# A ring of six split weight units in the expert layer, and an attention bias added by VectorE

## The chip, the cores and the metric

The kernel runs on one core of a Trainium2 chip. The metric is the device time of one execution in microseconds, the median of several runs.

## The reference, cut to what matters

Two transformer layers over 256 tokens of width 1024 in float32. The even layer mixes with eight heads of causal block attention beside a state-space branch and has a dense SwiGLU network. The odd layer has sixteen heads of dilated attention and eight SwiGLU experts, two for each token.

```
s = einsum(q, k) * scale + bias_h[:, rel_bucket(dist)]   # both attentions: a bias by distance, then a mask
p = softmax(s);  o = p @ v
...
g, u = split(x @ w_in[e], 2);  y_e = (silu(g) * u) @ w_down[e]    # 8 experts, w_in 1024 x 7168, w_down 3584 x 1024
out = sum over the token's two experts of gate * y_e
```

## The kernel before, in words

**Weight units.** Every large weight passes through SBUF in units of 128 x 2048 float32 (1 MB). SP loads a unit into one of six slots of `raw`. ScalarE copies it, rounded, into `w_hi` (`hi`, line 542), VectorE forms the rest `raw - w_hi` into `w_lo` (`lo`, line 833), and TensorE multiplies three times with them (`mm3`: hi by hi, hi by lo, lo by hi). `w_hi` and `w_lo` have three slots each (`CUT = 3`). TensorE waits in `arrive` for the unit's `lo`, and counts `w_used` when it has done with it. `hi` of unit n waits until unit n-3 is used, and the load of unit n waits for `lo` of unit n-6. Below, "a cut" is one `hi` with its `lo`.

**The order is written out by hand.** Each engine runs its list of instructions in order, so ScalarE and VectorE do cuts and all other work in one fixed sequence. In the expert layer each list keeps two units ahead of TensorE: before an action that follows TensorE's unit m, the cuts up to m+2 are issued.

**An expert** is 42 units: (gate 4, up 4) for each of three blocks of 1024 hidden columns, (2, 2) for the last of 512, and 4, 4, 4, 2 units of `w_down`. TensorE's order is: gate 0, up 0, gate 1, `turn(0)` (eight transposes of the activated block), up 1, down 0, gate 2, `turn(1)`, up 2, down 1, gate 3, `turn(2)`, `turn_slots` (the next expert's rows), up 3, down 2, `turn(3)`, down 3. ScalarE's `silu(n)` reads the gate block from PSUM into `s_w`, VectorE's `gate(n)` multiplies it with the up block into `a_w`, and ScalarE's and VectorE's `turned(n)` split the transposed block for `down(n)`. `outputs` copies the expert before's result out of PSUM, and SP stores it and loads the next rows. The loop runs seven rounds, and the eighth expert stands behind it without the cuts for a next one. All 16 possible runs of 128 rows reduce to eight here.

**Attention.** `logits(g)` on TensorE first multiplies a reversing permutation `rev` with the bias table `F` (float32, 512 columns, which TensorE does in two passes that the profile lists), then adds the products of q and k in the same PSUM bank. VectorE's `maxima(g)` (line 867) reduces the bank, ScalarE's `exps` follow, and TensorE transposes (`turn`) and multiplies with v (`values`) one and two steps later. There are 6 groups in the even layer and 12 in the odd one; most steps stand between the units of a projection, and the odd layer's last five stand behind it.

Of the kernel before, what the change touches and what calls it, by code (L numbers as in the profile page):

```python
# [15 lines left out]
P = 128  # L16
SEQ = 256
# [20 lines left out]
CUT = 3  # L38
UNIT = 2048
# [7 lines left out]
C_ID, C_UP, C_ONE, C_SU, C_JROW, C_REV, C_IDX, C_IDX8 = 0, 128, 256, 384, 512, 640, 768, 776  # L47
C_W = 784


def shape_constants():

    c = np.zeros((P, C_W), np.float32)
    i = np.arange(P)
    c[:, C_ID:C_ID + P] = np.eye(P)
    c[:, C_UP:C_UP + P] = i[:, None] <= i[None, :]
    c[:, C_ONE:C_ONE + P] = 1.0
    c[:, C_SU:C_SU + P] = i[:, None] < i[None, :]
    c[:, C_JROW:C_JROW + P] = i[None, :]
    c[:, C_REV:C_REV + P] = i[:, None] + i[None, :] == P - 1  # L60
# [6 lines left out]
    for col in range(2 * SEQ - 1):  # L67
        d = SEQ - 1 - col
# [51 lines left out]
def trunk(nc, x, rel_bias, ln_mix_g, ln_mix_b, ln_ffn_g, ln_ffn_b, even_w_in, even_conv_w,  # L120
# [11 lines left out]
    with ExitStack() as ctx:  # L132
# [17 lines left out]
        arena = sb("arena", [P, 17200])  # L150
# [23 lines left out]

        def area(at, n):
            return arena[:, at:at + n]
# [7 lines left out]
        rev = con[:, C_REV:C_REV + P]  # L184
# [35 lines left out]
        Pm = area(6144, TT * P).rearrange("p (t j) -> p t j", t=TT)  # L220
# [137 lines left out]

        block = ctx.enter_context(nc.Block())
# [3 lines left out]
        def _(sp):  # L363
# [166 lines left out]
        def _(act):  # L530
            unit = Tally()

            def hi():

                n = unit.n
                turn = 16 * (n // RAW + 1)
                for i, k in unit.loops:
                    turn = i * (16 * k // RAW) + turn
                act.wait_ge(raw_in[n % RAW], turn)
                if unit.loops or n >= CUT:  # L540
                    act.wait_ge(w_used, unit.at(CUT - 1))
                act.activation(w_hi[:, n % CUT, :], raw[:, n % RAW, :], ACT.Copy).then_inc(hi_done, 1)  # L542
                unit.up()
# [221 lines left out]
            def silu(n):  # L765
# [4 lines left out]
                act.activation(s_w[:, 0:STEPS[n]].rearrange("p (b s) -> p b s", b=banks), ps[:, 0:banks, :], ACT.Silu).then_inc(s_act, 1)  # L770
# [6 lines left out]
            def cuts(count):  # L777
                for _ in range(count):
                    hi()

            def expert(last=False):
                cuts(2)
                outputs(4)
                cuts(2)
                silu(0)
# [5 lines left out]
                silu(2)  # L791
                cuts(10)
                turned(2)
                silu(3)
                cuts(2)
                act.wait_ge(w_used, unit.at(2))
                gathered()
                cuts(4)
                turned(3)
                if not last:  # L800
                    cuts(2)

            gathered()
            act.wait_ge(rt_dve, 4)
# [10 lines left out]
        def _(dve):  # L815
# [12 lines left out]
            def lo():  # L828

                n = unit.n  # L830
                unit.up()
                dve.wait_ge(hi_done, unit.at())
                dve.tensor_tensor(w_lo[:, n % CUT, :], raw[:, n % RAW, :], w_hi[:, n % CUT, :].bitcast(F32), ALU.subtract).then_inc(lo_done, 1)  # L833
# [25 lines left out]
            def attention(heads, work, first, s_banks, banks):  # L859
                gs = groups(heads)  # L860

                def maxima(g):
                    t, hs = gs[g]
                    dve.wait_ge(s_ps, first + g + 1)
# [406 lines left out]
            def gate(n):  # L1271
                banks = STEPS[n] // 512
                dve.wait_ge(s_act, s_c.up())
                dve.wait_ge(w_used, unit.at(2))
                dve.tensor_tensor(a_w[:, 0:STEPS[n]].rearrange("p (b s) -> p b s", b=banks), s_w[:, 0:STEPS[n]].rearrange("p (b s) -> p b s", b=banks),
                                  ps[:, 2:2 + banks, :], ALU.mult).then_inc(a_dve, 1)
# [7 lines left out]
            def cuts(count):  # L1284
                for _ in range(count):
                    lo()

            gathered()

            def expert(last=False):  # L1290
                cuts(8)
                gate(0)
                cuts(4)
                turned(0)
                cuts(4)
                gate(1)
                cuts(8)
# [6 lines left out]
                cuts(4)  # L1304
                gate(2)
                cuts(6)
                turned(2)
                cuts(2)
                gate(3)
                gathered()  # L1310
                cuts(4)
                turned(3)
                if not last:
                    cuts(2)
# [21 lines left out]
        def _(pe):  # L1336
            unit = Tally()

            def arrive():

                slot = unit.n % CUT
                unit.up()
                pe.wait_ge(lo_done, unit.at())
                return slot
# [32 lines left out]
            def project(n, fresh=None, before=None):  # L1377
# [3 lines left out]
                for half in range(2):  # L1381
                    for j in range(4 if kind in TRANSPOSED else 2):
                        if before:
                            before(2 * n + half, j)
                        if j == 0:
# [7 lines left out]
                            w = [a[:, slot, :].rearrange("p (k n) -> p k n", k=4) for a in (w_hi, w_lo)]  # L1393
# [16 lines left out]
            def attention(heads, first, work, s_banks, t_banks, banks):  # L1410
                F = F_e if heads == EH else F_o
# [11 lines left out]
                def logits(g):  # L1423
# [5 lines left out]
                    mm(o.rearrange("p (h s) -> p h s", h=len(hs)), rev, F[:, hs[0]:hs[0] + len(hs), SEQ - w:SEQ], start=True)  # L1429
                    for m, h in enumerate(hs):  # L1430
                        ins = mm(o[:, m * w:(m + 1) * w], q[:, h, t * P:t * P + P], k[:, h // 2, 0:w])
# [23 lines left out]
            def out_products(m, n, slot, u, t, before=0, last=False):  # L1455


                w = [a[:, slot, :].rearrange("p (k n) -> p k n", k=2) for a in (w_hi, w_lo)]
# [62 lines left out]
            def attention_step(u):  # L1521
# [3 lines left out]
                if s == 0:  # L1525
# [4 lines left out]
                    pe.wait_ge(F_in, 16)  # L1530
# [117 lines left out]
            def ffn_up(fresh=None):  # L1648
# [4 lines left out]
                for bank in (4, 5):  # L1653
                    slot = arrive()
                    w = [a[:, slot, :].rearrange("p (k n) -> p k n", k=KC) for a in (w_hi, w_lo)]
# [9 lines left out]
            def ffn_down(buf, first=False, last=False):  # L1665
                pe.wait_ge(aT_l, t_c.up())
                slot = arrive()
                w = [a[:, slot, :].rearrange("p (k n) -> p k n", k=2) for a in (w_hi, w_lo)]
# [25 lines left out]
            def attention_step(s):  # L1694

                if s == 0:
                    pe.wait_ge(proj_sb, pieces_by[len(EVEN) + 1])
                    pe.wait_ge(F_in, 32)
# [81 lines left out]
            def up(bank, n):  # L1780
                banks = STEPS[n] // 512
                per = UNIT // STEPS[n]
                for u in range(KC // per):
                    slot = arrive()
                    w = [a[:, slot, :].rearrange("p (k n) -> p k n", k=per) for a in (w_hi, w_lo)]
# [13 lines left out]
            def down(n):  # L1799
                pe.wait_ge(aT_l, t_c.up())  # L1800
                for u in range(STEPS[n] // 256):
                    slot = arrive()
                    w = [a[:, slot, :].rearrange("p (k n) -> p k n", k=2) for a in (w_hi, w_lo)]
# [12 lines left out]
            with rounds(pe, n_runs, {unit: 42, xg_c: 2, y_c: 2, t_c: len(STEPS), a_c: len(STEPS)}):  # L1816
# [19 lines left out]
                pe.wait_ge(y_out, y_c.at() * 8)  # L1836
# [27 lines left out]
```

## Time and profile before

| | |
|---|---|
| median of 3 runs | 1643.89 us (1642.78 to 1644.56) |
| the profiled execution | 1645.79 us, span 1644.0 us |
| TensorE busy in the span | 1508.2 us (92%) |
| VectorE, ScalarE busy | 1171.3 us (71%), 984.7 us (60%) |
| expert layer | about 611 to 1615 us of the span, 8 experts |

Times in the rows count from the span's start. In a timeline the first number of a line is the start, the second the duration; what stands in brackets at its end is the idle time of that engine before it and the engine that ended it. Matmuls are pipelined, so the duration of one is longer than the distance to the next.

### The profile page before, as it was taken

What the parts mean: (1) busy time and instruction counts of PE and PEld (TensorE: products, weight loads), DVE (VectorE), ACT (ScalarE), POOL (GpSimd) and SP (SyncE); (2) the same over time, 40 slices, a digit from 0 to 9 for tenths busy, and PEclk for the clock granted to TensorE, in tenths of its full rate; (3) what the DMA queues carried; (4) which work ended last, traced back from release to release, by engine and by line L of the source; (5) the groups of instructions that cost most, each with busy time, mean ns of one, the idle gap of its engine ahead of it and who ended that gap; (6) DMA issues with size and microseconds to landing.
All of it is one profiled execution on the core that took longest, in us unless ns stands there. A gap on an engine that the chain in (4) does not pass through costs nothing.

```text
span 1644.0 us, 20769 instructions
## 1 busy us (share of the span) xinstructions
PE 1508.2 (92%) x7829; PEld 1278.5 (78%) x7829; DVE 1171.3 (71%) x875; ACT 984.7 (60%) x791; POOL 31.9 (2%) x39
## 2 busy tenths in 40 slices
PE   6999929999899979999999999999999999999992
PEld 6898729999788767877877877777777787887881
DVE  3579635544733468878888887887887887887894
ACT  3565414334354437767767667777777777776671
POOL 2000100000000010000000000000000000000000
PEclk9999969999999989999999999999999999999996
DMA  9433475465453239999998998999998998999972
GB/s 320 165 133 105 147 301 205 157 207 172 160 177 124 77 128 352 380 341 347 385 365 322 385 360 325 386 367 337 381 363 319 407 349 323 401 344 342 396 297 89
DMA packets 153031, 462.18 MB, mean 281 GB/s; under 512 B 7423, under 2 KB 30015, under 8 KB 152992
## 3 DMA queue, kind: packets, MB, share of 16 engines
q1 hardware_dynamic: 147200, 440.31, 72.1%
q0 software_dynamic: 5792, 21.34, 3.8%
q8 instruction: 26, 0.43, 0.1%
q14 instruction: 13, 0.11, 0.0%
HBM read 444.77 MB, written 16.84 MB: 281 GB/s over the span
## 4 chain that ended last, share of the span: by engine, by line
issue 62%; PE 27%; DVE 5%; DMA 3%; ACT 1%; POOL 1%; SPq 0%; POOLq 0%; DVEq 0%; ACTq 0%
PE ps L1347 26%; DMA arena<-in_ln_mix_b_dram 2%; DMA raw<-in_even_w_in_dram 1%; DVE stat L902 1%; DVE xn L910 1%; DVE xn L917 1%; DVE w_lo L833 0%; PE ps L1439 0%; DVE xn L930 0%; DVE t_lo L839 0%; DMA arena<-rows_by_slot,rows 0%; ACT arena L577 0%; PE ps L1373 0%; ACT w_hi L542 0%; POOL rows_by_slot L521 0%
## 5 line engine op out<-in xcount | busy, mean ns | idle before, releaser
L833 DVE TENSOR_TENSOR w_lo<-raw,w_hi 128x2048 fp32r<-128x2048 f32 x408 | 925.9, 2290 | 247.3 <-ACT w_hi L542 247.2
L542 ACT ACTIVATE w_hi<-raw 128x2048 fp32r<-128x2048 f32 x408 | 776.6, 1917 | 313.7 <-PE ps L1347 311.1
L1347 PE MATMUL ps<-w_hi,t_hi 128*128 128x512 f32 x1544 | 615.1, 398 | 43.6 <-DVE w_lo L833 20.6
L1347 PE MATMUL ps<-w_lo,t_hi 128*128 128x512 f32 x1544 | 606.9, 393 | 0.0
L1347 PE MATMUL ps<-w_hi,t_lo 128*128 128x512 f32 x1544 | 606.6, 393 | 0.0
L1347 PEld LDWEIGHTS ps<-w_hi,t_hi 128*128 128x128 f32 x1544 | 293.0, 190 | 118.4 <-DVE w_lo L833 51.6
L1347 PEld LDWEIGHTS ps<-w_hi,t_lo 128*128 128x128 f32 x1544 | 292.8, 190 | 62.1
L1347 PEld LDWEIGHTS ps<-w_lo,t_hi 128*128 128x128 f32 x1544 | 293.1, 190 | 58.3
L1347 PE MATMUL ps<-t_hi,w_hi 128*128 128x256 f32 x672 | 194.4, 289 | 6.6 <-DVE w_lo L1040 3.1
L1347 PE MATMUL ps<-t_lo,w_hi 128*128 128x256 f32 x672 | 192.6, 287 | 0.0
L1347 PE MATMUL ps<-t_hi,w_lo 128*128 128x256 f32 x672 | 192.5, 286 | 0.0
L1347 PEld LDWEIGHTS ps<-t_hi,w_hi 128*128 128x128 f32 x672 | 131.5, 196 | 8.6 <-DVE w_lo L1040 3.5
L1347 PEld LDWEIGHTS ps<-t_lo,w_hi 128*128 128x128 f32 x672 | 131.5, 196 | 0.4
L1347 PEld LDWEIGHTS ps<-t_hi,w_lo 128*128 128x128 f32 x672 | 131.3, 195 | 0.0
L1148 DVE TENSOR_TENSOR arena<-arena,ps 128x512 f32<-128x512 f32 x11 | 7.6, 688 | 77.4 <-PE ps L1347 77.4
L775 ACT ACTIVATE t_hi<-ps 128x1024 fp32r<-128x1024 f32 (+1 forms) x32 | 29.4, 920 | 50.1 <-PE ps L1796 50.1
L1347 PEld LDWEIGHTS ps<-arena 128*128 128x128 f32 x352 | 47.5, 192 | 11.4 <-issue 10.0
L1373 PE MATMUL ps<-con,xn 128*128 128x128 f32 x64 | 14.0, 388 | 45.6 <-DVE xn L917 38.0
L1347 PE MATMUL ps<-arena 128*128 128x64 f32 (+2 forms) x352 | 51.7, 288 | 1.0 <-DVE arena L995 1.0
L1373 PEld LDWEIGHTS ps<-con,xn 128*128 128x128 f32 x64 | 11.1, 200 | 48.0 <-DVE xn L917 40.0
L616 ACT ACTIVATE rstd<-rstd 128x1 f32<-128x1 f32 x8 | 1.6, 203 | 74.2 <-DVE rstd L906 74.2
L1281 DVE TENSOR_TENSOR t_lo<-ps,t_hi 128x1024 fp32r<-128x1024 f32 (+1 forms) x32 | 34.9, 1089 | 9.8 <-ACT t_hi L775 9.8
(201 smaller groups left out, 734.8 us busy)
## 6 DMA issues: line engine op xcount, KB each, us to landing
raw<-in_moe_w_in_dram SPq DMA_DIRECT2D x224, 1024.0 KB, 7.0
raw<-in_moe_w_down_dram SPq DMA_DIRECT2D x112, 1024.0 KB, 7.3
raw<-in_ffn_w_in_dram SPq DMA_DIRECT2D x22, 1024.0 KB, 5.3
raw<-in_even_w_in_dram SPq DMA_DIRECT2D x17, 1024.0 KB, 9.5
raw<-in_odd_w_qkv_dram SPq DMA_DIRECT2D x12, 1024.0 KB, 5.0
raw<-in_ffn_w_down_dram SPq DMA_DIRECT2D x11, 1024.0 KB, 4.8
rows_by_slot<-arena POOLq DMA_DIRECT2D x1, 8704.0 KB, 35.6
raw<-in_even_w_out_dram SPq DMA_DIRECT2D x6, 1024.0 KB, 4.8
```

The source lines that it names most:

```text
L542: act.activation(w_hi[:, n % CUT, :], raw[:, n % RAW, :], ACT.Copy).then_inc(hi_done, 1)
L616: act.activation(rstd[:, t, 1:2], rstd[:, t, 0:1], ACT.Sqrt).then_inc(ln_sd, 1)
L775: act.activation(gT_hi[:, 0:STEPS[n]].rearrange("p (b s) -> p b s", b=banks), ps[:, 6:6 + banks, :], ACT.Copy).then_inc(aT_h, 1)
L833: dve.tensor_tensor(w_lo[:, n % CUT, :], raw[:, n % RAW, :], w_hi[:, n % CUT, :].bitcast(F32), ALU.subtract).then_inc(lo_done, 1)
L902: mine(dve.bn_stats(stat[:, t, half, :], xn[:, t, 512 * half:512 * half + 512]))
L910: mine(dve.scalar_tensor_tensor(out=xn[:, t, :], in0=xn[:, t, :], scalar=mv[:, t, 0:1], in1=gb[:, 0, :], op0=ALU.subtract, op1=ALU.mult))
L917: dve.scalar_tensor_tensor(out=xn[:, t, cols], in0=xn[:, t, cols], scalar=rstd[:, t, 2:3], in1=gb[:, 1, cols], op0=ALU.mult, op1=ALU.add). ...
L1148: dve.tensor_tensor(a_sb, s_sb, ps[:, 5, :], ALU.mult).then_inc(a_dve, 1)
L1281: dve.tensor_tensor(gT_lo[:, 0:STEPS[n]].rearrange("p (b s) -> p b s", b=banks), ps[:, 6:6 + banks, :], gT_hi[:, 0:STEPS[n]].rearrange("p ...
L1347: return pe.matmul(o, a, b, start=start, stop=True, skip_group_check=True)
L1373: ins = pe.transpose(ps[:, b, c * SEQ + t * P:c * SEQ + t * P + P], src[:, t, col:col + P], ident)
```

## The change

In the expert layer the ring of split units gets six slots: the three old ones and three whose hi and lo parts lie in a tensor `spare`, which shares its memory with `arena`. The hand-written order of ScalarE and VectorE issues cuts up to four units ahead (`AHEAD`) through `cuts_until`. To free that memory, `s_w` is gone (silu and gate work in place in `a_w`), and `x_slot` and `y_slot` share one place, so SP loads the next rows only when the result is stored, eight loads later in its queue; TensorE's wait for the stored result ahead of `down(3)` is gone. In attention, the matmul with `rev` is gone, the table is built in the other direction, and VectorE adds it, read backwards, to the logits in PSUM. The wait for the table moves from TensorE to VectorE. The constants are 128 columns narrower.

```diff
+CUT_MOE = 6
+AHEAD = 4
-C_ID, C_UP, C_ONE, C_SU, C_JROW, C_REV, C_IDX, C_IDX8 = 0, 128, 256, 384, 512, 640, 768, 776
-C_W = 784
+C_ID, C_UP, C_ONE, C_SU, C_JROW, C_IDX, C_IDX8 = 0, 128, 256, 384, 512, 640, 648
+C_W = 656
...
-        x_slot = area(4096, D)
-        y_slot = area(5120, D)
-        a_w = area(7168, 1024)
-        s_w = area(8192, 1024)
+        x_slot = y_slot = area(15360, D)
+        a_w = area(14336, 1024)
...
+        cut_hi = [w_hi[:, i, :] for i in range(CUT)] + [spare[:, i, :] for i in range(3)]
+        cut_lo = [w_lo[:, i, :] for i in range(CUT)] + [spare[:, i, :] for i in range(3, 6)]
+
+        def cut_slot(n):
+
+            return n % (CUT if n < UNITS_MOE else CUT_MOE)
+
+        def cuts_until(cut, last):
+
+            made = [AHEAD]
+
+            def until(finished):
+                while made[0] < min(finished + AHEAD, 42 if last else 42 + AHEAD):
+                    cut()
+                    made[0] += 1
+                return made[0] - finished
+
+            return until
...
                     sp.dma_start(y_rows, y_slot).then_inc(y_out, 16)
-
-                    x_rows = slots[bass.ds(run * P + P, P), :]
-                    sp.wait_ge(ga_ps, run * 2 + 2)
-                    sp.dma_start(x_slot, x_rows).then_inc(slot_in, 16)
                     up_block(e, 0, 2)
                     up_block(e, FE, 2)
+
+                    x_rows = slots[bass.ds(run * P + P, P), :]
+                    sp.wait_ge(y_out, run * 16 + 16)
+                    sp.dma_start(x_slot, x_rows).then_inc(slot_in, 16)
...
-                if unit.loops or n >= CUT:
-                    act.wait_ge(w_used, unit.at(CUT - 1))
-                act.activation(w_hi[:, n % CUT, :], raw[:, n % RAW, :], ACT.Copy).then_inc(hi_done, 1)
...
+                else:
+                    act.wait_ge(w_used, unit.at(CUT_MOE - 1))
+                act.activation(cut_hi[cut_slot(n)], raw[:, n % RAW, :], ACT.Copy).then_inc(hi_done, 1)
...
+                cuts = cuts_until(hi, last)
+                outputs(cuts(0))
+                silu(0, cuts(4))
+                cuts(12)
                 turned(0)
-                silu(1)
-                cuts(12)
+                silu(1, cuts(12))
+                cuts(24)
                 turned(1)
+                silu(2, cuts(24))
+                cuts(34)
                 turned(2)
-                silu(3)
-                cuts(2)
-                act.wait_ge(w_used, unit.at(2))
+                silu(3, cuts(34))
+                act.wait_ge(w_used, unit.at(cuts(36)))
                 gathered()
-                cuts(4)
+                cuts(40)
                 turned(3)
-                if not last:
-                    cuts(2)
+                cuts(42)
...
+                    if g == 0:
+                        dve.wait_ge(F_in, 16 if heads == EH else 32)
                     dve.wait_ge(s_ps, first + g + 1)
...
-                    mine(dve.tensor_reduce(rmx[:, g % 2, 0:len(hs)], ps[:, s_banks[g % len(s_banks)], :].rearrange("p (h s) -> p h s", h=len(hs)), AX_X, ALU.max))
+                    mine(dve.tensor_tensor(s, s, F[:, hs[0]:hs[0] + len(hs), w - 1::-1], ALU.add))
+                    settle()
+                    mine(dve.tensor_reduce(rmx[:, g % 2, 0:len(hs)], s, AX_X, ALU.max))
...
+                gate(0, cuts(8))
+                cuts(12)
                 turned(0)
-                cuts(4)
-                gate(1)
-                cuts(8)
+                gate(1, cuts(16))
+                cuts(24)
                 turned(1)
...
+                gate(2, cuts(28))
+                cuts(34)
                 turned(2)
-                cuts(2)
-                gate(3)
+                gate(3, cuts(36))
                 gathered()
-                cuts(4)
+                cuts(40)
                 turned(3)
...
-                    mm(o.rearrange("p (h s) -> p h s", h=len(hs)), rev, F[:, hs[0]:hs[0] + len(hs), SEQ - w:SEQ], start=True)
...
-                pe.wait_ge(y_out, y_c.at() * 8)
                 down(3)
```

## Rows read from the trace of the kernel before

**Rows 1.** The page, part 1: busy time, share, instructions.

```profile
PE 1508.2 (92%) x7829; PEld 1278.5 (78%) x7829; DVE 1171.3 (71%) x875; ACT 984.7 (60%) x791; POOL 31.9 (2%) x39
```

**Rows 2.** Windows of one expert each, and the sum of eight.

```profile
864.00:990.00 126.00, 121.32 (x542) 99.26 (x541) 104.50 (x53) 90.89 (x57) 0.00 (x0) 0.99 0.94 357
...
sum 1008.00, PE 966.89 PEld 791.07 DVE 831.12 ACT 720.43 POOL 0.70; mean PE 120.86 PEld 98.88 DVE 103.89 ACT 90.05 POOL 0.09
```

**Rows 3.** Groups of instructions by shape, 740 to 1600 us.

```profile
L542 ACT ACTIVATE w_hi<-raw 128x2048 fp32r<-128x2048 f32 x289 | 549.6, 1918 | 184.6 <-PE ps L1347 184.5
L1347 PE MATMUL ps<-w_hi,t_hi 128*128 128x512 f32 x1155 | 458.8, 397 | 29.5 <-DVE w_lo L833 17.7 <-DVE t_lo L1281 11.8
```

**Rows 4.** Timeline of TensorE in the third expert.

```profile
880.87 0.50 PE L1347 MATMUL ps<-w_hi,t_hi 128*128 128x512 f32 x1 [1.16 <-DVE w_lo L833]
...
897.33 1.03 PE L1796 MATMUL ps<-con,arena 128*128 128x128 f32 x8
...
903.22 0.39 PE L1347 MATMUL ps<-w_lo,t_hi 128*128 128x512 f32 x1
903.45 0.39 PE L1347 MATMUL ps<-w_hi,t_lo 128*128 128x512 f32 x1
904.52 0.50 PE L1347 MATMUL ps<-w_hi,t_hi 128*128 128x512 f32 x1 [0.69 <-DVE w_lo L833]
...
973.94 0.50 PE L1347 MATMUL ps<-w_hi,t_hi 128*128 128x512 f32 x1 [0.18 <-DVE w_lo L833]
...
982.09 0.49 PE L1347 MATMUL ps<-w_hi,t_hi 128*128 128x512 f32 x1 [1.97 <-DVE t_lo L1281]
...
983.60 0.63 PE L1347 MATMUL ps<-w_hi,t_hi 128*128 128x512 f32 x1
984.03 0.63 PE L1347 MATMUL ps<-w_lo,t_hi 128*128 128x512 f32 x1
```

**Rows 5.** Timeline of ScalarE and VectorE at that expert's first silu.

```profile
874.37 1.28 ACT L770 ACT_TABLE_LOAD   x1 [0.86 <-PE ps L1347]
...
878.52 6.70 DVE L833 TENSOR_TENSOR w_lo<-raw,w_hi 128x2048 fp32r<-128x2048 f32 x3 [2.69 <-ACT w_hi L542]
```

**Rows 6.** Timeline of VectorE and ScalarE at that expert's end.

```profile
965.36 4.53 DVE L833 TENSOR_TENSOR w_lo<-raw,w_hi 128x2048 fp32r<-128x2048 f32 x2 [1.06 <-ACT w_hi L542]
...
978.96 2.29 DVE L833 TENSOR_TENSOR w_lo<-raw,w_hi 128x2048 fp32r<-128x2048 f32 x1 [0.67 <-ACT w_hi L542]
980.16 0.60 ACT L775 ACTIVATE t_hi<-ps 128x512 fp32r<-128x512 f32 x1 [1.24 <-PE ps L1796]
981.16 0.68 DVE L1281 TENSOR_TENSOR t_lo<-ps,t_hi 128x512 fp32r<-128x512 f32 x1
```

**Rows 7.** Windows of 9 us (PEclk, DMA share, GB/s last), and a row of the loads.

```profile
882.00:891.00 9.00, 9.00 (x42) 7.43 (x41) 8.35 (x5) 5.57 (x4) 0.00 (x0) 1.00 1.01 350
918.00:927.00 9.00, 9.00 (x41) 7.46 (x40) 7.71 (x4) 6.15 (x4) 0.00 (x0) 1.00 1.02 409
...
raw<-in_moe_w_in_dram SPq DMA_DIRECT2D x224, 1024.0 KB, 7.0
```

**Rows 8.** Attention between projection units of the even layer: TensorE, VectorE.

```profile
74.98 1.02 PE L1347 MATMUL ps<-arena,con 128*128 128x512 f32 x2
75.84 1.03 PE L1347 MATMUL ps<-arena 128*128 128x256 f32 x4
...
85.70 0.69 DVE L867 TENSOR_REDUCE rmx<-ps 128x2 f32<-128x512 f32 x1 [2.31 <-PE ps L1347]
```

**Rows 9.** A row of the page: a float32 product with one operand in PSUM.

```profile
L1148 DVE TENSOR_TENSOR arena<-arena,ps 128x512 f32<-128x512 f32 x11 | 7.6, 688 | 77.4 <-PE ps L1347 77.4
```

**Rows 10.** Timeline behind the odd layer's projection: VectorE, TensorE.

```profile
543.15 0.69 DVE L867 TENSOR_REDUCE rmx<-ps 128x2 f32<-128x512 f32 x1 [3.18 <-PE ps L1347]
546.45 0.47 PE L1347 MATMUL ps<-w_hi,t_hi 128*128 128x512 f32 x1 [1.19 <-DVE t_lo L839]
...
566.62 2.29 DVE L833 TENSOR_TENSOR w_lo<-raw,w_hi 128x2048 fp32r<-128x2048 f32 x1 [2.89 <-ACT w_hi L542]
```

More of the change, by code:

```diff
@@ L66, in shape_constants @@
     hot = np.zeros((BUCKETS + 1, 2, 512), np.float32)
-    for col in range(2 * SEQ - 1):
-        d = SEQ - 1 - col
+    for col in range(P + SEQ - 1):
+        d = col - (P - 1)
         if d < 0:
@@ L173, in trunk @@
         runs = sb("runs", [1, 2], mybir.dt.int32)
+        with nc.sbuf_tensor("arena", [P, 17200], F32) as arena:
+            pass
+        spare = sb("spare", [P, 6, UNIT], F32R)
         def area(at, n):
@@ L183, in trunk @@
         jrow = con[:, C_JROW:C_JROW + P]
-        rev = con[:, C_REV:C_REV + P]
         PADW = SEQ + CONV - 1
@@ L539, in hi @@
                 act.wait_ge(raw_in[n % RAW], turn)
-                if unit.loops or n >= CUT:
-                    act.wait_ge(w_used, unit.at(CUT - 1))
-                act.activation(w_hi[:, n % CUT, :], raw[:, n % RAW, :], ACT.Copy).then_inc(hi_done, 1)
+                if n < UNITS_MOE + CUT - 1:
+                    if unit.loops or n >= CUT:
+                        act.wait_ge(w_used, unit.at(CUT - 1))
+                elif not unit.loops and n < UNITS_MOE + AHEAD:
+                    act.wait_ge(w_used, UNITS_MOE)
+                else:
+                    act.wait_ge(w_used, unit.at(CUT_MOE - 1))
+                act.activation(cut_hi[cut_slot(n)], raw[:, n % RAW, :], ACT.Copy).then_inc(hi_done, 1)
                 unit.up()
@@ L763, in outputs, with silu @@
                     act.activation(y_slot[:, 512 * b:512 * b + 512], ps[:, 4 + b, :], ACT.Copy).then_inc(y_sb, 1)
-            def silu(n):
+            def silu(n, ahead):
                 banks = STEPS[n] // 512
-                act.wait_ge(w_used, unit.at(2))
+                act.wait_ge(w_used, unit.at(ahead))
                 act.wait_ge(a_dve, a_c.at())
                 a_c.up()
-                act.activation(s_w[:, 0:STEPS[n]].rearrange("p (b s) -> p b s", b=banks), ps[:, 0:banks, :], ACT.Silu).then_inc(s_act, 1)
+                act.activation(a_w[:, 0:STEPS[n]].rearrange("p (b s) -> p b s", b=banks), ps[:, 0:banks, :], ACT.Silu).then_inc(s_act, 1)
             def turned(n):
@@ L775, in turned @@
                 act.activation(gT_hi[:, 0:STEPS[n]].rearrange("p (b s) -> p b s", b=banks), ps[:, 6:6 + banks, :], ACT.Copy).then_inc(aT_h, 1)
-            def cuts(count):
-                for _ in range(count):
-                    hi()
             def expert(last=False):
-                cuts(2)
-                outputs(4)
-                cuts(2)
-                silu(0)
-                cuts(8)
+                cuts = cuts_until(hi, last)
+                outputs(cuts(0))
+                silu(0, cuts(4))
+                cuts(12)
                 turned(0)
-                silu(1)
-                cuts(12)
+                silu(1, cuts(12))
+                cuts(24)
                 turned(1)
-                silu(2)
-                cuts(10)
+                silu(2, cuts(24))
+                cuts(34)
                 turned(2)
-                silu(3)
-                cuts(2)
-                act.wait_ge(w_used, unit.at(2))
+                silu(3, cuts(34))
+                act.wait_ge(w_used, unit.at(cuts(36)))
                 gathered()
-                cuts(4)
+                cuts(40)
                 turned(3)
-                if not last:
-                    cuts(2)
+                cuts(42)
             gathered()
+            hi()
+            hi()
             act.wait_ge(rt_dve, 4)
@@ L832, in lo @@
                 dve.wait_ge(hi_done, unit.at())
-                dve.tensor_tensor(w_lo[:, n % CUT, :], raw[:, n % RAW, :], w_hi[:, n % CUT, :].bitcast(F32), ALU.subtract).then_inc(lo_done, 1)
+                slot = cut_slot(n)
+                dve.tensor_tensor(cut_lo[slot], raw[:, n % RAW, :], cut_hi[slot].bitcast(F32), ALU.subtract).then_inc(lo_done, 1)
             def transposed_lo(n):
@@ L1269, in gathered, with gate @@
                                       xg_hi[:, 4 * b:4 * b + 4, :].rearrange("p c j -> p (c j)").bitcast(F32), ALU.subtract).then_inc(xg_l, 1)
-            def gate(n):
+            def gate(n, ahead):
                 banks = STEPS[n] // 512
                 dve.wait_ge(s_act, s_c.up())
-                dve.wait_ge(w_used, unit.at(2))
-                dve.tensor_tensor(a_w[:, 0:STEPS[n]].rearrange("p (b s) -> p b s", b=banks), s_w[:, 0:STEPS[n]].rearrange("p (b s) -> p b s", b=banks),
+                dve.wait_ge(w_used, unit.at(ahead))
+                dve.tensor_tensor(a_w[:, 0:STEPS[n]].rearrange("p (b s) -> p b s", b=banks), a_w[:, 0:STEPS[n]].rearrange("p (b s) -> p b s", b=banks),
                                   ps[:, 2:2 + banks, :], ALU.mult).then_inc(a_dve, 1)
@@ L1282, in turned @@
                                   gT_hi[:, 0:STEPS[n]].rearrange("p (b s) -> p b s", b=banks).bitcast(F32), ALU.subtract).then_inc(aT_l, 1)
-            def cuts(count):
-                for _ in range(count):
-                    lo()
             gathered()
+            lo()
+            lo()
             def expert(last=False):
-                cuts(8)
-                gate(0)
-                cuts(4)
+                cuts = cuts_until(lo, last)
+                gate(0, cuts(8))
+                cuts(12)
                 turned(0)
-                cuts(4)
-                gate(1)
-                cuts(8)
+                gate(1, cuts(16))
+                cuts(24)
                 turned(1)
@@ L1303, in expert @@
                         mine(dve.tensor_scalar(xn[:, t, :], xn[:, t, :], ALPHA, None, ALU.mult))
-                cuts(4)
-                gate(2)
-                cuts(6)
+                gate(2, cuts(28))
+                cuts(34)
                 turned(2)
-                cuts(2)
-                gate(3)
+                gate(3, cuts(36))
                 gathered()
-                cuts(4)
+                cuts(40)
                 turned(3)
-                if not last:
-                    cuts(2)
+                cuts(42)
             all_but_last = dve.value_load(runs[0:1, 1:2], min_val=NE - 1, max_val=RUNS - 1)
@@ L1339, in arrive @@
             def arrive():
-                slot = unit.n % CUT
+                slot = cut_slot(unit.n)
                 unit.up()
@@ L1392, in project @@
                                 slot = arrive()
-                            w = [a[:, slot, :].rearrange("p (k n) -> p k n", k=4) for a in (w_hi, w_lo)]
+                            w = [a[slot].rearrange("p (k n) -> p k n", k=4) for a in (cut_hi, cut_lo)]
                         for k in range(4):
@@ L1455, in out_products @@
             def out_products(m, n, slot, u, t, before=0, last=False):
-                w = [a[:, slot, :].rearrange("p (k n) -> p k n", k=2) for a in (w_hi, w_lo)]
+                w = [a[slot].rearrange("p (k n) -> p k n", k=2) for a in (cut_hi, cut_lo)]
                 toks = slice(t * P, t * P + P)
@@ L1654, in ffn_up @@
                     slot = arrive()
-                    w = [a[:, slot, :].rearrange("p (k n) -> p k n", k=KC) for a in (w_hi, w_lo)]
+                    w = [a[slot].rearrange("p (k n) -> p k n", k=KC) for a in (cut_hi, cut_lo)]
                     for j in range(2):
@@ L1667, in ffn_down @@
                 slot = arrive()
-                w = [a[:, slot, :].rearrange("p (k n) -> p k n", k=2) for a in (w_hi, w_lo)]
+                w = [a[slot].rearrange("p (k n) -> p k n", k=2) for a in (cut_hi, cut_lo)]
                 for t in range(TT):
@@ L1784, in up @@
                     slot = arrive()
-                    w = [a[:, slot, :].rearrange("p (k n) -> p k n", k=per) for a in (w_hi, w_lo)]
+                    w = [a[slot].rearrange("p (k n) -> p k n", k=per) for a in (cut_hi, cut_lo)]
                     for k in range(per):
@@ L1802, in down @@
                     slot = arrive()
-                    w = [a[:, slot, :].rearrange("p (k n) -> p k n", k=2) for a in (w_hi, w_lo)]
+                    w = [a[slot].rearrange("p (k n) -> p k n", k=2) for a in (cut_hi, cut_lo)]
                     for k in range(2):
```

12 lines of the change are left out of this document (5 added, 7 removed).

## The prediction

> **What bounds the kernel now.** I read the page first: TensorE is busy 92% of the span [rows 1], so only its idle time and its own work can pay. Then the windows of one expert each: eight of them hold 1008 us, nearly two thirds of the span, and TensorE is busy for 967 [rows 2]. The 41 us left, plus clock loss, are all that a better order can win there. Next the groups by shape: what TensorE waits for in the experts is VectorE's `w_lo` and, once an expert, the split of the transposed block, `t_lo`; ScalarE's idle time before its cuts is TensorE's doing to within 0.1 of 184.6 us, so it waits for a used slot, never for a load [rows 3]. Last the timeline of one expert, for the places. In a steady stretch matmuls start 0.23 us apart [rows 4], so a unit of 12 takes 2.72 us, and the ring's lead of two units is 5.4 us.
>
> The timeline shows five losses an expert [rows 4], with the same shape in the others. Each is the bracket plus 0.16 us, as the second shows: from 903.45 to 904.52 less one distance of 0.23 is 0.84, and its bracket says 0.69. (a) 880.87: 1.32 us, behind the first silu, where ScalarE loads a table, 1.28 us [rows 5], and the cut behind it comes late: VectorE idles 2.69 us for it [rows 5]. (b) 904.52: 0.84 us, and (c) the same again at 939.05, a place like it, each behind a `turned` and a silu. (d) 973.94: 0.34 us, behind `turned(2)`. (e) 982.09: 2.13 us, for `turned(3)`, which no matmul covers, as `down(3)` follows `turn(3)` directly. Behind (e) the granted clock falls in six of the eight experts: matmuls start 0.43 us apart (983.60 to 984.03) for eight of them, so 8 x 0.2 = 1.6 us more, at 1.2 GHz instead of 2.4.
>
> **The ring.** *Losses (a) to (d).* The cut that is late is the one behind the silu. With four units issued ahead it is the unit that TensorE wants four units later, 4 x 2.72 = 10.9 us. The longest delay is at silu 0: table 1.28 [rows 5], the silu itself (under 1.1), a `hi` of 1.92 [rows 3] and a `lo` of about 2.3 [rows 6], together 6.6 us. At silu 1 and 2 it is `turned` and silu in place of the table, a little less. So 4 us of cover stay, and all four losses go. Nor does VectorE run short over the whole: it is busy 104.5 us in an expert [rows 2], and a round of about 122 leaves it 17. (a) counts 7 times, since the eighth expert stands outside the loop and does not show it: 7 x 1.32 + 8 x (0.84 + 0.84 + 0.34) = 25.4 us.
>
> *Loss (e).* It stays, as nothing stands between `turn(3)` and `down(3)` after the change either. But what stands ahead of `turned(3)` on VectorE must be followed. Before, VectorE idled 0.67 us ahead of its cut at 978.96, waiting for a slot, finished it at 981.25, and `turned(3)` on VectorE began at 981.16 although ScalarE's half was over at 980.76 [rows 6]. After, slots do not hold it up. From 965.36 to 969.9 it makes two cuts [rows 6], then gate(3) and two `gathered`, three products of 512 columns like the row of 0.69 [rows 9], 0.6 apart, to 971.7, then four cuts 2.2 apart, so it is free at 980.5 on the old scale. TensorE gets there 0.34 earlier, as (d) is gone, so ScalarE's half ends at 980.76 - 0.34 = 980.42, and VectorE begins at 980.5, not 981.16: 0.66 earlier, of which (d) was 0.34. The other 0.32 an expert is 2.6 us. VectorE comes free only as ScalarE is done, so any late cut eats it; bounds 0 and 2.6, I take 2.0. *The clock.* I keep six falls in eight; none at all would give 9.6 us, eight would cost 3.2. Both go into the range.
>
> *Loads.* The ring of `raw` still has six slots, so a load has the same time as before from its slot's release to its cut: six units, 16.3 us, less the cut; the median landing takes 7.0 us [rows 7]. Needed are 42 loads and two slot transfers of half a MB, 45.1 MB in 122.4 us = 368 GB/s, against 357 now [rows 2]. Stretches run at 409 GB/s, but others show a full share at 350 [rows 7]. I take no loss; the bound on the other side is below. The next rows' load now stands behind eight more loads on SP and behind the stored result, which was sent 8 x 2.7 = 22 us earlier; `turn_slots` needs the rows some 14 units after that, so neither SP nor TensorE stops. TensorE's dropped wait ended nothing in the trace: 0. Silu and gate in place move the same elements: 0, since silu(n+1) already stood behind `turned(n)` on ScalarE.
>
> Ring: 25.4 + 2.0 = 27.4 us.
>
> **The bias.** The matmul with `rev` takes TensorE 0.86 us, from 74.98 to 75.84 [rows 8], at 18 groups 15.5 us. VectorE gets a float32 sum of 512 columns more. The nearest row, a product of that size, takes 0.69 us [rows 9]; none reads backwards or writes PSUM, so I bound it by 0.69 and twice that, take 0.69, and 0.72 with the gap to the next. In the projections the step is TensorE's: VectorE idles 2.31 us before its `maxima` in the even layer [rows 8], and the new step is 0.86 shorter and its work 0.72 longer, 1.58 < 2.31. At 1.38 us for the add it fits too (0.86 + 1.38 = 2.24). Even layer: 6 x 0.86 = 5.2 us. The odd layer's idle before `maxima` is longer still. Behind the projection two places do not have that cover. At 543.15 TensorE has run into the chain maxima, exps, ScalarE's and VectorE's split, and waits 1.19 us [rows 10]: the add takes the matmul's place in the chain, 0.14 us gained instead of 0.86. In the last group exps are followed on ScalarE by a `hi`, for which VectorE's cut at 566.62 waits [rows 10], and behind this cut stands the division that TensorE needs: again about 0.15. Odd layer: 10 x 0.86 + 0.3 = 8.9 us. With the add at twice the row those two places lose 1.4 us. The narrower constants save 64 KB ahead of the first weights, 0.2 us at 350 GB/s. Bias: 14.3 us.
>
> The Trainium skill (VectorE: DVE Perf Modes, Mode 1× (REGULAR) — the baseline) says that the baseline rate takes float32, odd strides and PSUM operands alike; by it the add costs the row's 0.69 us and the upper bound falls away. No row here shows a backward read.
>
> **Sum.** 27.4 + 14.3 = 41.7 us. The profiled execution took 1645.8 and would take 1604.1; the median is 1.9 lower, so 1602.2 us.
>
> **Rivals.**
>
> *The transfers are the bound.* For it: the DMA engines' share is 1.01 at only 350 GB/s in one window, and the mean is 357 [rows 2, 7]. If 357 were all they give, an expert could not take less than 126 us, the ring would win nothing, and only the bias pays: 1643.9 - 14.3 = 1629.6. Against it: the window at 409 GB/s [rows 7], and no cut waited for a load [rows 3]. A middle case, where slow windows let the lead run out now and then, gives back a third to two thirds of the ring: 1611 to 1621. The Trainium skill (DMA: Bandwidth & Descriptors, Where 436 GB/s comes from) has HBM bind transfers to SBUF at about 358 GB/s a core; by that rule the full rival holds. The 409 GB/s of one window speak against it as a ceiling, its closeness to the mean of 357 for it. Full rival 8%, middle 12%.
>
> *VectorE's cuts stand in front of `turned(3)`* (the other sign). Four cuts now precede it, and it can't overtake them. If they come late, by raw data or by ScalarE's work, TensorE waits uncovered. It turns the total when VectorE reaches it 41.7 / 8 = 5.2 us later than I worked out, more than two cuts of 2.3. At three cuts, 6.9 us an expert, the time is 1602.2 + 55 = 1657. Against it: the slots release these cuts some units earlier than before. 3%.
>
> *The ring does not do what it says,* since some wait still ties ScalarE to the old lead. Then only the bias is left, 1630 again; the waits in the diff allow five units, so 3%.
>
> **How the numbers follow.** My forecast 1602.2 us has 74%; its own range, with the clock (-9.6 to +3.2), loss (e) (-1 to +2) and the add (+1.4), is 1592 to 1609. The middle case has 12%, the full transfer bound and the dead ring together 11%, the slower case 3%. The range of 8 in 10 takes the forecast's and the middle case: 1592 to 1622. A measurement tells about 0.2%, 3.3 us: the cases give faster 97% and slower 3%; of the 97 I move one to no change, for a dead ring whose late cuts also cost what the bias wins.
>
> **What would show it.** In the changed profile the sum of eight expert windows is about 27 us shorter; TensorE's waits for `w_lo` in the experts go from 17.7 us [rows 3] to about 0; the wait for `t_lo` stays, once an expert, near 1.6 instead of 1.97 us; the clock falls behind it in most experts; the DMA rate is near 368 GB/s and still no cut waits for a load; the table load at the silu is still there. In attention a step is 0.86 us shorter and has one more VectorE row of 0.69 us, and the wait at 546.45 [rows 10] grows to about 1.9. I am wrong if ScalarE's idle time is ended by loads (transfers), if the wait for `t_lo` grows, or if the add is far over 0.69 us.

## The result, and the profile after

The changed kernel takes 1603.61 us (median of 4 runs, 1602.68 to 1605.23) against 1644.2 before: a ratio of 0.9756, 95% interval 0.9739 to 0.9773. The forecast was 1602.2. Its profiled execution took 1603.83 us, its span is 1602.0. The total is nearly the forecast, but not by the forecast's terms: several of them were off by 1 to 14 us, with both signs, and nearly cancelled.

The page of the changed kernel, part 1, and the windows of one expert (columns as in [rows 2]):

```profile
PE 1490.3 (93%) x7793; PEld 1267.6 (79%) x7793; DVE 1170.5 (73%) x893; ACT 972.3 (61%) x791; POOL 31.9 (2%) x39
```

```profile
840.80:963.20 122.40, 120.91 (x544) 98.76 (x544) 103.24 (x53) 89.13 (x57) 0.00 (x0) 1.00 0.97 368
```

Where [rows 2] have 121.32 us of TensorE's work in 126, with a granted clock of 0.99, TensorE is now busy 120.91 of 122.4 with a full clock, and the loads run at 368 GB/s. What it waits for in the experts, and what ScalarE's cuts wait for, from the list of waits, 600 to 1530 us (waited in total, times, longest):

```profile
PE ps L1370 <- DVE t_lo L1310: 10.4, 7, 1.5
```

```profile
ACT w_hi L567 <- PE ps L1370: 36.9, 46, 0.8
ACT spare L567 <- PE ps L1370: 35.5, 42, 0.9
...
ACT spare L567 <- DMA raw<-in_moe_w_in_dram: 4.8, 6, 1.3
```

The waits for `w_lo`, 17.7 us in [rows 3], are gone from the list. Only the one for `t_lo` is left. Six cuts waited for a load, which none did before; the lead hid it. Now TensorE's timeline at one expert's end, and further up in two stretches, on `spare` and on `w_hi`:

```profile
882.42 0.39 PE L1370 MATMUL ps<-spare,t_lo 128*128 128x512 f32 x1
882.65 0.63 PE L1370 MATMUL ps<-spare,t_hi 128*128 128x512 f32 x2
883.12 0.39 PE L1370 MATMUL ps<-spare,t_lo 128*128 128x512 f32 x1
...
895.13 0.39 PE L1370 MATMUL ps<-w_hi,t_hi 128*128 128x512 f32 x1
...
895.81 0.39 PE L1370 MATMUL ps<-w_hi,t_hi 128*128 128x512 f32 x1
...
958.62 0.73 PE L1370 MATMUL ps<-spare,t_hi 128*128 128x512 f32 x2 [1.49 <-DVE t_lo L1310]
```

Three matmuls on `spare` take 883.12 - 882.42 = 0.70 us, on `w_hi` and `w_lo` 895.81 - 895.13 = 0.68. That is 3% on half of the units, and nothing in the rows of before told of it. The wait before `down(3)` is 1.49 us instead of 1.97, and no fall of the clock follows it in any of the eight experts. ScalarE and VectorE at the same place:

```profile
951.03 6.69 DVE L854 TENSOR_TENSOR w_lo<-raw,w_hi 128x2048 fp32r<-128x2048 f32 x3
957.17 0.60 ACT L800 ACTIVATE t_hi<-ps 128x512 fp32r<-128x512 f32 x1 [3.09 <-PE ps L1815]
957.80 0.69 DVE L1310 TENSOR_TENSOR t_lo<-ps,t_hi 128x512 fp32r<-128x512 f32 x1
```

VectorE ends its last cut at 957.72 and ScalarE its half of the split at 957.77, so VectorE is ready 0.05 us before it is wanted, where in [rows 6] it came 0.4 late.

Attention, the even layer (TensorE, then VectorE with the new row) and three places in the odd one:

```profile
79.42 1.02 PE L1370 MATMUL ps<-arena 128*128 128x256 f32 x4
```

```profile
80.48 0.70 DVE L894 TENSOR_TENSOR ps<-ps,arena 128x512 f32<-128x512 f32 x1 [0.73 <-PE ps L1370]
81.22 0.69 DVE L896 TENSOR_REDUCE rmx<-ps 128x2 f32<-128x512 f32 x1
```

```profile
483.33 1.13 PE L1370 MATMUL ps<-arena 128*128 128x256 f32 x4 [0.86 <-ACT arena L586]
534.83 0.47 PE L1370 MATMUL ps<-w_hi,t_hi 128*128 128x512 f32 x1 [1.92 <-DVE t_lo L860]
557.00 1.09 PE L1396 MATMUL ps<-con,arena 128*128 128x128 f32 x8 [2.05 <-DVE arena L914]
```

The bias matmul is gone. VectorE still idles before its work in the even layer, 0.73 us instead of 2.31 [rows 8]. Read backwards and written to PSUM, the add takes 0.70 us, about the same as the row next to it. At 534.83 and 557.00 TensorE waits 0.7 and 0.6 us longer than before; the wait of 0.86 at 483.33 is new. Two rows of the kernel before belong to this, TensorE at the place of 557.00 and VectorE ahead of a `maxima` in the odd layer's projection:

```profile
570.56 1.97 PE L1373 MATMUL ps<-con,arena 128*128 128x128 f32 x8 [1.45 <-DVE arena L885]
```

```profile
500.57 0.69 DVE L867 TENSOR_REDUCE rmx<-ps 128x2 f32<-128x512 f32 x1 [0.30 <-PE ps L1347]
```

### The profile page after: what moved, and what is told of

It is laid out like the page before. It is cut to its first block, busy times and chain, and to the rows that moved or that the text cites. A ratio compares the mean times of both kernels' runs of the same rounds, so it can differ in the third digit from the quotient of the medians.

```text
span 1602.0 us, 20722 instructions
## 1 busy us (share of the span) xinstructions
PE 1490.3 (93%) x7793; PEld 1267.6 (79%) x7793; DVE 1170.5 (73%) x893; ACT 972.3 (61%) x791; POOL 31.9 (2%) x39
## 4 chain that ended last, share of the span: by engine, by line
issue 62%; PE 26%; DVE 6%; DMA 3%; ACT 2%; POOL 1%; SPq 0%; POOLq 0%; DVEq 0%; ACTq 0%
PE ps L1370 25%; DMA arena<-in_ln_mix_b_dram 2%; DMA raw<-in_even_w_in_dram 1%; DVE w_lo L854 1%; DVE stat L931 1%; DVE xn L939 1%; DVE xn L946 1%; ACT w_hi L567 0%; DVE xn L959 0%; PE ps L1460 0%; DMA arena<-rows_by_slot,rows 0%; ACT arena L602 0%; DVE t_lo L860 0%; ACT arena L623 0%; POOL rows_by_slot L541 0%
## 5 line engine op out<-in xcount | busy, mean ns | idle before, releaser
L854 DVE TENSOR_TENSOR w_lo<-raw,w_hi 128x2048 fp32r<-128x2048 f32 x240 | 539.9, 2287 | 82.3 <-ACT w_hi L567 82.3
L567 ACT ACTIVATE w_hi<-raw 128x2048 fp32r<-128x2048 f32 x240 | 450.7, 1914 | 128.5 <-PE ps L1370 126.0
L854 DVE TENSOR_TENSOR spare<-raw,spare 128x2048 fp32r<-128x2048 f32 x168 | 378.4, 2288 | 91.2 <-ACT spare L567 91.2
L1370 PE MATMUL ps<-spare,t_hi 128*128 128x512 f32 x1344 | 423.4, 396 | 11.9 <-DVE t_lo L1310 11.9
L1370 PE MATMUL ps<-w_hi,t_hi 128*128 128x512 f32 x872 | 345.7, 396 | 8.1 <-DVE t_lo L860 3.7
L567 ACT ACTIVATE spare<-raw 128x2048 fp32r<-128x2048 f32 x168 | 318.2, 1914 | 43.2 <-PE ps L1370 36.4
L1370 PE MATMUL ps<-w_hi,t_lo 128*128 128x512 f32 x872 | 341.9, 392 | 0.0
L1370 PE MATMUL ps<-w_lo,t_hi 128*128 128x512 f32 x872 | 341.9, 392 | 0.0
L1370 PEld LDWEIGHTS ps<-spare,t_hi 128*128 128x128 f32 x1344 | 250.6, 187 | 73.4 <-DVE w_lo L854 12.1
L1370 PE MATMUL ps<-spare,t_lo 128*128 128x512 f32 x672 | 265.1, 394 | 0.0
L800 ACT ACTIVATE t_hi<-ps 128x1024 fp32r<-128x1024 f32 (+1 forms) x32 | 29.4, 919 | 135.2 <-PE ps L1815 135.2
```

The lines of the kernel that those rows point to most:

```text
L567: act.activation(cut_hi[cut_slot(n)], raw[:, n % RAW, :], ACT.Copy).then_inc(hi_done, 1)
L800: act.activation(gT_hi[:, 0:STEPS[n]].rearrange("p (b s) -> p b s", b=banks), ps[:, 6:6 + banks, :], ACT.Copy).then_inc(aT_h, 1)
L854: dve.tensor_tensor(cut_lo[slot], raw[:, n % RAW, :], cut_hi[slot].bitcast(F32), ALU.subtract).then_inc(lo_done, 1)
L1370: return pe.matmul(o, a, b, start=start, stop=True, skip_group_check=True)
```

## The experiments

Every time below is beside the kernel before, at 1643.6 to 1644.5 us in its own runs.

**Ring alone, and bias alone.** The diff of the change, split in two.

```diff
 e2: CUT_MOE, AHEAD, cuts_until, spare, x_slot = y_slot, a_w in place; attention, tables and constants as before
 e3: rev gone, table turned, tensor_tensor(s, s, F[..., w - 1::-1], ALU.add); experts as before
```

> The ring of six and the new order of the expert layer alone, attention and its tables as before. The prediction has 27.4 us for the ring and 14.3 for the bias. The profile of the changed kernel has 29.4 us from the first matmul of the experts to the last down block, and 12.3 ahead of it. So this kernel should take 1643.9 - 29.5 = about 1614.5 us. If part of the ring's gain hung on the bias (through the clock), it would be above 1618.

> The bias added by VectorE alone, the expert layer as before. The prediction has 14.3 us for it, 1629.6 us; the changed kernel against the ring alone has 12.2 us, about 1632 us. If the profile again shows the clock falling around 169 us and twice as long around 560 us, those two falls are the price of the longer idle times and of no part of the ring. The five losses of the expert layer and its falls of the clock should stand as before.

Measured: ring 1615.8 us (ratio 0.9819, 0.9803 to 0.9836), 28.6 us faster; bias 1631.3 us (0.992, 0.9903 to 0.9937), 12.3 us faster. The two add up to the whole, 40.9 of 40.6, so neither is seen to hang on the other; the runs of the bias alone lie between 1627.3 and 1634.8 us, and its gain is 10.4 to 15.9 us by its interval, so this holds to some 3 us. Behind the odd layer's projection the bias alone takes 41.6 us from the transposes of attention to the first matmul of the experts (557.75 to 599.38), the changed kernel too (557.00 to 598.62), the kernel before 40.4 (570.56 to 610.92) and the ring alone 40.3: this loss goes with the bias. A fall of the clock near 170 us does not go with it in the same way. TensorE stops for 1.81 us ahead of that place in all eleven kernels; the clock fell behind it in four of the eight that have the bias (the changed kernel, the bias alone, and two experiments below, the extra copy and the turn ahead with `spare` in its old place) and in none of the three without. With the bias alone the experts keep their five stops and six falls.

**The place of `spare`.** `arena` and `spare` moved up by 64 bytes in each partition.

```diff
+        skip = sb("skip", [P, 16])
         with nc.sbuf_tensor("arena", [P, 17200], F32) as arena:
             pass
```

> The changed kernel with arena and spare moved up by 64 bytes in each partition, so that they start at a multiple of 128 bytes as w_hi and w_lo do; nothing else. Theory A (the place of spare): matmuls of 512 columns that read spare now start 0.227 us apart like those on w_hi, not 0.233, so an expert takes about 120.4 us instead of 121.8 and the kernel 1593 to 1597 us. Theory B (the fuller traffic of loads and cuts slows the matmuls, wherever they read): no change, 1603 to 1604 us, and 0.233 stays on spare.

Measured: 1588.7 us (0.9664, 0.965 to 0.9677), 14.9 us faster than the changed kernel. TensorE's timeline, in a stretch on `spare` and at two experts' ends:

```profile
858.93 0.61 PE L1371 MATMUL ps<-spare,t_hi 128*128 128x512 f32 x2
859.38 0.39 PE L1371 MATMUL ps<-spare,t_lo 128*128 128x512 f32 x1
859.61 0.61 PE L1371 MATMUL ps<-spare,t_hi 128*128 128x512 f32 x2
...
951.72 0.73 PE L1371 MATMUL ps<-spare,t_hi 128*128 128x512 f32 x2 [1.54 <-DVE t_lo L1311]
...
1071.83 0.72 PE L1371 MATMUL ps<-spare,t_hi 128*128 128x512 f32 x2 [1.53 <-DVE t_lo L1311]
```

Three matmuls on `spare` now take 0.68 us, an expert 1071.83 - 951.72 = 120.11 us instead of 121.83, under the same load traffic (374 GB/s). Theory A holds, B falls, though the time lies 4 us below A's 1593 to 1597: an expert came out 0.3 us shorter than expected, and more was gained ahead of the experts. The 1.7 us an expert are 13.7 of the 14.9. The rest is ahead of the experts, where the fall of the clock near 169 us, 1.6 us in the changed kernel, did not come; that its absence has to do with the shift is not shown.

**Is it any remainder?** The same with 96 bytes, so `spare` starts 32 bytes past a multiple of 128; and the kernel before with `w_hi` and `w_lo` 64 bytes past one.

```diff
 e9:
+        skip = sb("skip", [P, 24])
 e7, on the kernel before:
+        skip = sb("skip", [P, 16])
         w_hi = sb("w_hi", [P, CUT, UNIT], F32R)
...
+        skip2 = sb("skip2", [P, 16])
         t_hi = sb("t_hi", [P, 12 * SEQ], F32R)
```

> The changed kernel with arena and spare moved up by 96 bytes, so that they start 32 bytes past a multiple of 128. If any remainder slows the matmul, the distance on spare is 0.233 us or more and the time 1602 us or above; if only the remainder of 64 does, 0.227 us and about 1589 us.

> The kernel before with w_hi and w_lo moved up by 64 bytes, so that they start 64 bytes past a multiple of 128, and all t_hi and later tensors kept at their old remainder or better. If the place of the moving operand slows a matmul of 512 columns by 0.0067 us, the experts' 8 x 42 units of 12 matmuls lose 8 x 42 x 12 x 0.0067 = 27 us where TensorE sets the pace, less what the stalls for w_lo absorb: 1660 to 1671 us. If the place does not matter, 1644 us.

Measured: 1602.7 us at 32 bytes (two runs), 0.233 us between matmuls on `spare` again. And 1653.8 us for the kernel before with its ring moved (1.0061, 1.0046 to 1.0076). From its timeline:

```profile
982.78 0.49 PE L1349 MATMUL ps<-w_hi,t_hi 128*128 128x512 f32 x1 [1.90 <-DVE t_lo L1283]
...
984.05 0.39 PE L1349 MATMUL ps<-w_hi,t_lo 128*128 128x512 f32 x1
984.28 0.39 PE L1349 MATMUL ps<-w_hi,t_hi 128*128 128x512 f32 x1
984.51 0.39 PE L1349 MATMUL ps<-w_lo,t_hi 128*128 128x512 f32 x1
984.75 0.39 PE L1349 MATMUL ps<-w_hi,t_lo 128*128 128x512 f32 x1
...
1109.59 0.49 PE L1349 MATMUL ps<-w_hi,t_hi 128*128 128x512 f32 x1 [1.91 <-DVE t_lo L1283]
```

So 0.70 us for three (984.75 - 984.05) on the old ring too: the slower matmul of 512 columns comes with the place, on both tensors. My number, 1660 to 1671, was too high. An expert takes 126.81 us, against 124.5 in the one expert of before that had no fall of the clock: 2.3 us more, not 3.4, as the stalls shrank by some 0.7. And seven of eight experts had no fall, where six had one before, which gives back 8 us: 8 x 2.3 - 8 = 10 us, as measured.

The expectation left out one thing. Ahead of the experts this kernel is not slower: its first matmul of the experts starts at 607.97 against 610.92, of which 1.2 us were gained by an earlier start. In the dense network the split weights are also the other operand, loaded into TensorE ahead of matmuls whose 256 moving columns lie in `t_hi` and `t_lo`. Of these, the kernel before and then the one with the moved ring:

```profile
329.44 0.28 PE L1347 MATMUL ps<-t_hi,w_hi 128*128 128x256 f32 x1
...
331.96 0.28 PE L1347 MATMUL ps<-t_hi,w_hi 128*128 128x256 f32 x1
```

```profile
327.01 0.28 PE L1349 MATMUL ps<-t_hi,w_hi 128*128 128x256 f32 x1
...
329.48 0.28 PE L1349 MATMUL ps<-t_hi,w_hi 128*128 128x256 f32 x1
```

Twenty-one of them take 2.52 us before and 2.47 with the ring 64 bytes further, 2% less. So the place that slows a matmul when the ring is its moving operand speeds one up when the ring is its loaded operand. Whether an operand's own place counts, or how the two lie to each other, is open.

**The clock.** A copy of 512 columns on VectorE in front of its half of the split.

```diff
                 dve.wait_ge(aT_h, t_c.up())
+                if pause:
+                    dve.tensor_copy(gT_lo[:, 0:512], gT_hi[:, 0:512].bitcast(F32)).then_inc(lull, 1)
+                    lull_c.up()
+                    dve.wait_ge(lull, lull_c.at())
```

> The changed kernel with one more copy of 512 columns on VectorE in front of its half of the split that down(3) waits for, some 0.4 to 0.5 us, once an expert. TensorE's idle time there grows from 1.49 us to about 1.95, as in the kernel before (1.97). Theory A (the clock fell because this idle time was that long): falls of the clock come back in most experts, 1.6 us each, and the kernel is 8 x 0.45 + about 10 = 13 us slower than the changed one. Theory B (the falls hung on the four other stalls of the expert before, which are gone): no falls, 3.6 us slower.

Measured: 1611.5 us (two runs), 7.9 us slower than the changed kernel. Two experts' ends, the first with a fall of the clock (0.43 us from 837.99 to 838.42), the second without:

```profile
837.37 0.83 PE L1376 MATMUL ps<-spare,t_hi 128*128 128x512 f32 x2 [1.95 <-DVE t_lo L1315]
837.99 0.63 PE L1376 MATMUL ps<-spare,t_lo 128*128 128x512 f32 x1
838.42 1.06 PE L1376 MATMUL ps<-spare,t_hi 128*128 128x512 f32 x2
...
961.20 0.73 PE L1376 MATMUL ps<-spare,t_hi 128*128 128x512 f32 x2 [1.95 <-DVE t_lo L1315]
```

Three experts of eight have a fall, 1.5 us each, and 8 x 0.46 + 3 x 1.5 = 8.2 us. That lies between the theories: the length of this stop decides whether falls can come, since the other four stalls were still gone, but not in every expert. Whether those stalls make falls more frequent is open. Over all profiles: no fall behind any of the 40 stops of 1.48 to 1.54 us (five kernels with eight each), one in eight behind 1.90 to 1.91, three in eight behind 1.95, six in eight behind 1.96 to 2.00 (twice). What tells the falling from the others at one length is open.

**How much lead.** Cuts three units ahead instead of four.

```diff
-AHEAD = 4
+AHEAD = 3
...
             gathered()
             hi()
-            hi()
```

> The changed kernel with the cuts issued three units ahead instead of four (same six slots). Theory of the prediction: the longest delay of a cut, at the first silu, is 6.6 us, three units are 8.2 us, so all waits for w_lo stay away and the time is within 2 us of the changed kernel. Rival: the order needs the fourth unit; then a wait behind the first silu is back, about 1 us an expert, 1611 us or more.

Measured: 1602.2 us (0.9746, 0.9731 to 0.9761), the same as with four. No wait of TensorE for `w_lo` came back in the experts. ScalarE's cuts waited for loads far more often, 70 times and 54.8 us in all between 600 and 1530 us against 6 times and 4.8 us, but none of it reached TensorE. In time, the fourth unit buys nothing here.

**Covering the last stop.** `turn(3)` and its split ahead of the last unit of `down(2)`; in the second kernel with the 64 bytes as well.

```diff
                 for u in range(STEPS[n] // 256):
+                    if before_last and u == STEPS[n] // 256 - 1:
+                        before_last()
                     slot = arrive()
...
-                down(2)
-                turn(3)
+                down(2, lambda: turn(3))
                 down(3)
...
-                cuts(40)
+                cuts(38)
                 turned(3)
```

> The changed kernel with turn(3) and its split moved ahead of the last unit of down 2, spare where it was. 1603.6 - 13 = about 1590.5 us; the matmuls on spare stay at 0.233 us. Rival: the split then comes late on VectorE, which now has fewer cuts behind it, and the next expert's first units wait: 1597 us or more.

> The 64-byte shift together with turn(3) and its split moved ahead of the last unit of down 2, so that this unit, 2.72 us, covers the split. From the shifted kernel's 1588.7 us: the wait of 1.53 us before down(3) and its ramp of 0.16 go, 8 x 1.7 = 13.5 us, so about 1575 us, if the loads can follow: an expert of 118.4 us needs 45.1 MB in it, 381 GB/s. Rival (the loads become the bound): TensorE waits for w_lo again and the kernel stays at 1580 us or above.

Measured: 1589.6 us alone (0.9667, 0.9652 to 0.9682), 1574.4 with both (0.9582, 0.9569 to 0.9596), the fastest of all, 29.2 us below the changed kernel. An expert of the latter:

```profile
833.20:951.80 118.60, 118.60 (x543) 98.56 (x542) 102.89 (x53) 89.31 (x58) 0.00 (x0) 1.00 0.98 381
```

TensorE waits for nothing in the experts any more, at 381 GB/s. The loads are still not the bound, at a DMA share of 0.98.

## Why the prediction came out right, and where its steps did not

From the first matmul of the experts to that of the last `down(3)` the kernel before takes 610.92 to 1609.50, the changed one 598.62 to 1567.83: 998.6 and 969.2 us, a gain of 29.4 where I had 27.4. Its terms:

- *Losses (a) to (d), 25.4 us: the mechanism right,* all four are gone, and a lead of three would have been enough. The term was too small by 4.4 us, though: each loss had a restart that I did not count. In the kernel before, TensorE's timeline goes on behind (d) like this, and from 973.94 the first three matmuls take 0.80 us and the next three 0.69 instead of 0.68:

```profile
974.74 0.40 PE L1347 MATMUL ps<-w_hi,t_hi 128*128 128x512 f32 x1
...
975.43 0.39 PE L1347 MATMUL ps<-w_hi,t_hi 128*128 128x512 f32 x1
```

  About 0.14 us for each of 31 stalls.
- *Loss (e), 2.0 us: mis-sized.* It is 8 x (1.97 - 1.49) = 3.8 us, more than the upper bound of 2.6. VectorE starts its half 0.63 us behind ScalarE's (957.17, 957.80) instead of 1.00 (980.16, 981.16), and TensorE goes on 0.82 us behind VectorE's start instead of 0.93; the second part was not in the working. The rival of cuts in front of `turned(3)` was near: VectorE was ready with 0.05 us to spare.
- *The clock, 0 us: failed.* I kept six falls in eight. None came. An expert of before with a fall takes 126.05 us (856.04 to 982.09), the one without 124.46, so this is 6 x 1.6 = 9.6 us more, which the range allowed for. The stop had become shorter than those that are followed by falls: with the extra copy it was 1.95 us again, and three falls came back.
- *The same matmul rate: failed,* as a step that the prediction did not even list. It reckoned the units at 2.72 us each. Those on `spare` take 2.80, 8 x 21 x 12 x 0.0067 = 13.5 us lost, and the shift by 64 bytes shows that it is the place.

The sum 25.4 + 4.4 + 3.8 + 9.6 - 13.5 is 29.7, 0.3 us above the 29.4 measured. So that the ring came out near 27.4 is luck: 15.8 us more than forecast in three terms, and 13.5 less by a step that the forecast did not list. And the 2 us that the ring gained over its forecast are the 2 us that the bias, next, fell short of its own.

The bias: 14.3 expected, 12.3 us found from the expert layer's start (610.92 to 598.62) and 12.3 alone. The matmul, the add's 0.70 us and the cover in the even layer were right, and so were the two places behind the projection. Four things were not:

- *"The odd layer's idle before `maxima` is longer still"* is wrong. In that projection VectorE idled 0.30 us before it (500.57), not over 2.31. The cover that the forecast took from it was not there, and it failed for one group: at 483.33 the exps of the group before, 0.73 us later by the add, hold up a `hi` and the evacuation of a projection that TensorE needs. TensorE waits 0.86 us, and the group gains 0.26 us instead of 0.86, so 0.6 us are lost.
- *The clock near 169 us,* priced at nothing: a fall that before did not have, 1.6 us.
- *Behind the projection* (570.56 to 610.92 before, 557.00 to 598.62 after) the changed kernel takes 1.3 us more. The granted clock is low in parts of this stretch in both kernels, but over different work: before, the eight transposes at 570.56 already run at half speed, 1.97 us, and after they do not, 1.09, while more of the work behind them does. That the clock makes up all of the 1.3 us is not shown.
- *The start:* the first weights were used 1.7 us sooner (18.39 to 16.70) instead of 0.2. In the kernel with the moved ring, which has the old constants, that start is 1.2 us sooner too, so it is mostly not the narrower constants.

14.3 - 0.6 - 1.6 - 1.3 + 1.5 is 12.3.

The transfers: not the bound, as forecast, though "no cut waits for a load" was wrong (4.8 us in six waits, all hidden). The Trainium skill (DMA: Bandwidth & Descriptors, Where 436 GB/s comes from) has about 358 GB/s as the limit of HBM to SBUF; the fastest kernel here holds 381 over whole experts, so the measurement decides against it as a ceiling for one core working alone. On the add, the Trainium skill (VectorE: DVE Perf Modes, Mode 1× (REGULAR) — the baseline) has float32, odd strides and PSUM operands all run at the baseline rate, and the trace agrees: 0.70 us, read backwards and written into PSUM, against 0.69 for the forward product of [rows 9].

## What to carry to other kernels

Where a chain of helpers must stay ahead of TensorE, size the lead by the longest detour in the helpers' fixed order (here 6.6 us, so three units of 2.72), and then look for the stops that no lead can cover and give them a unit of work to hide behind. When a change moves an operand to another place in SBUF, compare the distance of matmuls there with the old place before anything else. A sum that comes out right is no proof of its terms: take each one from the profile after.

## What the runs showed of the hardware

- A float32r matmul of 512 columns starts 0.227 us after the one before when its moving operand, the one whose 512 columns are multiplied (here the ring), lies at a multiple of 128 bytes in its partition, and 0.233 at 32 or 64 bytes past one (five placements, on two tensors; the places are counted from the start of the first tensor in the program). With the ring as the loaded operand, under 256 moving columns, 64 bytes past a multiple gave 0.118 us instead of 0.120 (one pair of kernels). Other remainders and shapes were not tried.
- The first matmul behind a stop is followed by a slower stretch: three take 0.80 us and the next three 0.69, instead of 0.68, some 0.14 us for each stop.
- The granted clock fell from 2.4 to 1.2 GHz, for about eight matmuls of 512 columns and at a cost of some 1.6 us, behind stops of 1.90 us and more in some experts, never behind stops of 1.54 us and less in the same place. At another place, behind one stop of 1.81 us between 166 and 175 us that all eleven kernels have, it fell in four of them.
- One core, working alone, loaded 381 GB/s over whole experts, in loads of 1 MB.
